# Two attention loops: mask and exponentials in place in PSUM, normalisation out of PSUM

## The chip, the core and the metric

The kernel runs on one core of a Trainium2 chip. The metric is the device time of one launch in microseconds (us); smaller is better. The core's engines are named as in the profile: PE (TensorE, matrix products and transposes), DVE (VectorE), ACT (ScalarE), POOL (GpSimd) and SP, which here only issues weight loads. PE writes into PSUM (eight banks of 512 fp32 per partition); DVE and ACT read and write PSUM and SBUF; POOL works in SBUF.

## What is computed

Two transformer blocks follow each other on 256 rows of width 1024: a depth-2 block (sparse attention, feed-forward, a gated linear recurrence, feed-forward) and a third layer (gated linear attention beside latent attention, then feed-forward). The change touches the two attentions. Both compute, for every head and every 128-row block of queries:

```python
# first: 16 heads of 64, 2 key heads, keys limited to the 64 best of an index score
logits = einsum('bqgrd,bqkgd->bqgrk', qg, k_sel) * (ATT_HEAD_DIM ** -0.5)
logits = where(valid, logits, -inf)
p = softmax(logits, axis=-1)
o = einsum('bqgrk,bqkgd->bqgrd', p, v_sel)
# second: 8 heads, key of 128 + 64 rotary, chunk mask
s = (einsum('bqhd,bkhd->bhqk', qn_b, k_nope) + einsum('bqhr,bkr->bhqk', qp_b, k_pe)) * scale
s = where(mask, s, -inf)
p = softmax(s, axis=-1)
o = einsum('bhqk,bkhd->bqhd', p, v)
```

The kernel expresses the choice of keys and the mask as a bias that is added to the logits (`sbias` in the first, `mbias` in the second: 0 or a very negative number).

## The kernel before

Every engine has its own program, written out in order; engines meet at semaphores wrapped in a class `Signal` (`up` counts a signal, `due` gives the next count to wait for, `seen` the last count waited for, `skip` passes some over). Nothing is reordered by a scheduler. Weights come as 168 tiles of 1 MB through a ring of six buffers: SP loads a tile, ACT rounds it to the high part `wh` (L347), POOL subtracts to get the low part `wl` (L351), and PE does three products per step (L367 to L369). A buffer is loaded again when PE is done with its tile.

Attention is written once, in three functions that run side by side: `attend_pe`, `attend_act` and `attend_dve`. The first attention (`dsa_*`) calls them with 8 pairs of heads, the second (`mla_*`) with 4. In what follows, loop 1 and loop 2 are these two calls. A pair's logits fill 384 columns of each of two banks, 0 and 1 for even pairs, 2 and 3 for odd ones (128 columns for the first block of queries, 256 for the second). For pair i:

- logits(i), PE: L734 and L735 in loop 1, L1927 and L1929 in loop 2, signal `lg_ps`.
- masked(i), DVE: L818 adds the bias, reads PSUM and writes the SBUF buffer `lg[i % 3]`, signal `lg_free`; L824 and L825 take the row maxima; L828 scales them, signal `nmx_ready`.
- exps(i), ACT: four exponentials with sums in place in `lg` (L793), signal `p_ready`.
- normalised(i), DVE: reciprocal (L834) and four multiplications in place in `lg` (L840), signal `pn_ready`.
- transposes(i), PE: six 128x128 transposes of `lg` into banks 4 and 5 (L778), signal `pt_ps`.
- copy of the transposes to SBUF, ACT (L801), signal `pts_done`.
- value(i), PE: products with the values into bank 6 or 7 (L742 to L744, or L1937 to L1939), signal `ot_ps`.
- outputs(i), ACT (L937 or L1985) and DVE (L1023 or L2040): high and low part of the result.

The order on each engine is fixed by these functions. PE: logits(0), logits(1), then for each i: logits(i+2), transposes(i), value(i-1). DVE: masked(0), masked(1), normalised(0), then for each i: masked(i+2), normalised(i+1), outputs(i-1). ACT: exps(0), exps(1), then for each i: copy(i), outputs(i-1), exps(i+2). Before logits(i+2), which overwrites the banks of pair i, PE waits for `lg_free` of pair i, that is, for L818 alone. `mla_pe` starts loop 2 after its own projections, and after either loop PE goes on with the output projection, tile after tile.

Of the kernel before, what the change touches and what calls it, by code (L numbers as in the profile page):

```python
# [11 lines left out]
ALU = mybir.AluOpType  # L12
# [6 lines left out]
P = 128  # L19
# [144 lines left out]
def build(nc, A, out, marks):  # L164
    ctx = ExitStack()
    with ctx:
        def sb(name, shape, dt=F32):
            return ctx.enter_context(nc.sbuf_tensor(name, shape, dt))

        def sem(name):  # L170
            return ctx.enter_context(nc.semaphore(name))
# [22 lines left out]
        small = sb("small", [P, 128])  # L194
# [9 lines left out]
        def cut(at, *shape):  # L204

            n = math.prod(shape)
            assert at + n <= ARENA
            ap = arena[:, at:at + n]
            if len(shape) == 2:
                ap = ap.rearrange("p (a b) -> p a b", a=shape[0])  # L210
            if len(shape) == 3:
                ap = ap.rearrange("p (a b c) -> p a b c", a=shape[0], b=shape[1])
            if len(shape) == 4:
                ap = ap.rearrange("p (a b c d) -> p a b c d", a=shape[0], b=shape[1], c=shape[2])
            return ap
# [21 lines left out]
        lg = [cut(at, 2, 3 * P) for at in (13216, 13984, 12288)]  # L237
# [38 lines left out]
        ps = ctx.enter_context(nc.psum_tensor("ps", [P, 8, 512], F32))  # L276
# [7 lines left out]
        act_step, dve_step, pool_step = Signal(sem("act_step")), Signal(sem("dve_step")), Signal(sem("pool_step"))  # L284

        def signals(names):
            return [Signal(sem(n)) for n in names.split()]
# [14 lines left out]
        iq_rot, iqt_ps, iqt_done, ix_ps, relu_done, q_copied, taken, best = signals(  # L302
            "iq_rot iqt_ps iqt_done ix_ps relu_done q_copied taken best")
        q_rot, qt_ps, qt_done, sel_done = signals("q_rot qt_ps qt_done sel_done")
        lg_ps, lg_free, nmx_ready, p_ready, pn_ready, pt_ps, pts_done, ot_ps, oh_done = signals(
            "lg_ps lg_free nmx_ready p_ready pn_ready pt_ps pts_done ot_ps oh_done")
        s_done, h_mul, h_ready = signals("s_done h_mul h_ready")


# [51 lines left out]
        V = nc.vector  # L361
# [277 lines left out]
        def dsa_pe(pe):  # L639
# [98 lines left out]
            def weighted(i, e, pt, last_of_pair):  # L738
# [5 lines left out]
                return mm(o[:, P:T], val[1], pt[:, 2 * P:3 * P], start=False, stop=True)  # L744

            attend_pe(pe, HEADS // 2, logits, weighted)
            pe.wait_ge(x_ready.sem, x_ready.due(pe, 2))
            for j in range(4):
# [7 lines left out]
        def attend_pe(pe, pairs, logits, weighted):  # L756
            def value(i):
                pe.wait_ge(pts_done.sem, pts_done.due(pe))
                if i >= 2:

                    pe.wait_ge(x_ready.sem, x_ready.due(pe))
                for e in range(2):
                    last = weighted(i, e, pts[:, i % 2, e, :], e)
                last.then_inc(ot_ps.sem, ot_ps.up())

            for i in range(2):
                logits(i).then_inc(lg_ps.sem, lg_ps.up())
            for i in range(pairs):
                if i + 2 < pairs:
                    pe.wait_ge(lg_free.sem, lg_free.due(pe))  # L770
                    logits(i + 2).then_inc(lg_ps.sem, lg_ps.up())
                pe.wait_ge(pn_ready.sem, pn_ready.due(pe))
                if i >= 1:

                    pe.wait_ge(pts_done.sem, pts_done.seen(pe) + 1)
                for e in range(2):
                    for c in range(3):
                        last = nc.tensor.transpose(ps[:, 4 + e, c * P:(c + 1) * P],  # L778
                                                   lg[i % 3][:, e, c * P:(c + 1) * P], ident[:])
                last.then_inc(pt_ps.sem, pt_ps.up())  # L780
                if i >= 1:
                    value(i - 1)
            value(pairs - 1)
            lg_free.skip(pe, 2)

        def attend_act(act, pairs, scale, outputs):
            def exps(i):
                act.wait_ge(nmx_ready.sem, nmx_ready.due(act))
                for e in range(2):
                    for t, (c0, c1) in enumerate(((0, P), (P, 3 * P))):  # L790
                        at = 8 + 8 * (i % 2) + 2 * e + t
                        x = lg[i % 3][:, e, c0:c1]
                        ins = nc.scalar.activation(x, x, ACT.Exp, bias=small[:, at + 4:at + 5], scale=scale,  # L793
                                                   accum_out=small[:, 16 + at:17 + at])
                ins.then_inc(p_ready.sem, p_ready.up())

            exps(0)
            exps(1)
            for i in range(pairs):
                act.wait_ge(pt_ps.sem, pt_ps.due(act))  # L800
                nc.scalar.activation(pts[:, i % 2, :, :], ps[:, 4:6, 0:3 * P], ACT.Copy  # L801
                ).then_inc(pts_done.sem, pts_done.up())
                if i >= 1:
                    act.wait_ge(ot_ps.sem, ot_ps.due(act))
                    outputs(i - 1)
                if i + 2 < pairs:
                    exps(i + 2)
            act.wait_ge(ot_ps.sem, ot_ps.due(act))
            outputs(pairs - 1)

        def attend_dve(dve, pairs, scale, bias, outputs):
            def masked(i):
                dve.wait_ge(lg_ps.sem, lg_ps.due(dve))
                x = lg[i % 3]
                if i >= 3:

                    dve.wait_ge(pt_ps.sem, pt_ps.seen(dve) + i - 2)
                V.tensor_tensor(x, ps[:, 2 * (i % 2):2 * (i % 2) + 2, 0:3 * P],  # L818
                                bias.unsqueeze(1).to_broadcast([P, 2, 3 * P]), ALU.add
                ).then_inc(lg_free.sem, lg_free.up())  # L820
                dve.wait_ge(lg_free.sem, lg_free.now())
                at = 8 + 8 * (i % 2)
                mx = small[:, at:at + 4].rearrange("p (e t) -> p e t", e=2)
                V.tensor_reduce(mx[:, :, 0], x[:, :, 0:P], AX.X, ALU.max)  # L824
                V.tensor_reduce(mx[:, :, 1], x[:, :, P:3 * P], AX.X, ALU.max  # L825
                ).then_inc(dve_step.sem, dve_step.up())
                dve.wait_ge(dve_step.sem, dve_step.now())
                V.tensor_scalar(small[:, at + 4:at + 8], small[:, at:at + 4], -scale, None, ALU.mult  # L828
                ).then_inc(nmx_ready.sem, nmx_ready.up())

            def normalised(i):
                dve.wait_ge(p_ready.sem, p_ready.due(dve))
                at = 24 + 8 * (i % 2)
                V.reciprocal(small[:, at + 4:at + 8], small[:, at:at + 4]).then_inc(dve_step.sem, dve_step.up())  # L834
                dve.wait_ge(dve_step.sem, dve_step.now())
                for e in range(2):
                    for t, (c0, c1) in enumerate(((0, P), (P, 3 * P))):
                        x = lg[i % 3][:, e, c0:c1]
                        w = at + 4 + 2 * e + t
                        ins = V.tensor_scalar(x, x, small[:, w:w + 1], None, ALU.mult)  # L840
                ins.then_inc(pn_ready.sem, pn_ready.up())

            masked(0)
            masked(1)
            normalised(0)
            for i in range(pairs):
                if i + 2 < pairs:
                    masked(i + 2)
                if i + 1 < pairs:
                    normalised(i + 1)  # L850
                if i >= 1:
                    dve.wait_ge(oh_done.sem, oh_done.due(dve))
                    outputs(i - 1)
            pt_ps.skip(dve, pairs)
            dve.wait_ge(oh_done.sem, oh_done.due(dve))
            outputs(pairs - 1)
# [1036 lines left out]
        def mla_pe(pe):  # L1893
# [39 lines left out]
            def weighted(i, e, pt, _):  # L1933
# [5 lines left out]
                return mm(o_[:, P:T], val[1], pt[:, 2 * P:3 * P], start=False, stop=True)  # L1939

            attend_pe(pe, MH // 2, logits, weighted)
            pe.wait_ge(x_ready.sem, x_ready.due(pe, 2))
            for j in range(4):
# [265 lines left out]
```

## Time and profile before

| | us |
|---|---|
| median of 3 runs | 1200.99 (1200.72 to 1201.28) |
| the profiled execution, its own time | 1200.21 |
| span of its trace | 1198.3 |
| loop 1 in the trace, first logits to last outputs | 62.84 to 104.53 |
| loop 2 in the trace, first logits to last outputs | 925.88 to 953.09 |

The trace covers one execution. PE is busy in 92% of the span. The loops are two short places where it is not the only one at work: in loop 1 DVE and ACT are nearly full, in loop 2 PE is.

### The profile page before, as it was taken

What the parts mean: (1) busy time and instruction counts of PE and PEld (TensorE: products, weight loads), DVE (VectorE), ACT (ScalarE), POOL (GpSimd) and SP (SyncE); (2) the same over time, 40 slices, a digit from 0 to 9 for tenths busy, and PEclk for the clock granted to TensorE, in tenths of its full rate; (3) what the DMA queues carried; (4) which work ended last, traced back from release to release, by engine and by line L of the source; (5) the groups of instructions that cost most, each with busy time, mean ns of one, the idle gap of its engine ahead of it and who ended that gap; (6) DMA issues with size and microseconds to landing.
All of it is one profiled execution on the core that took longest, in us unless ns stands there. A gap on an engine that the chain in (4) does not pass through costs nothing.

```text
span 1198.3 us, 15747 instructions
## 1 busy us (share of the span) xinstructions
PE 1105.0 (92%) x6630; PEld 961.8 (80%) x6630; DVE 468.6 (39%) x826; ACT 554.3 (46%) x746; POOL 818.6 (68%) x297
## 2 busy tenths in 40 slices
PE   7969999999999756899999999999887998999997
PEld 7857878888899645688888889999886896788886
DVE  4595311139606899731111041721245535111102
ACT  6663454353354564344434335355643534544430
POOL 4550399879498576359988848886575273898880
PEclk9989999999999975899999999999998999999999
DMA  9201655555365400175555535554344144655540
GB/s 360 98 10 40 247 205 176 185 194 184 141 234 188 141 1 1 55 272 184 189 195 177 176 141 193 193 177 142 109 149 164 36 141 158 227 195 176 182 169 36
DMA packets 27733, 186.94 MB, mean 156 GB/s; under 512 B 3200, under 2 KB 3456, under 8 KB 6288
## 3 DMA queue, kind: packets, MB, share of 16 engines
q1 hardware_dynamic: 25472, 179.32, 42.7%
q10 hardware_dynamic: 2192, 6.62, 1.8%
q8 instruction: 53, 0.87, 0.3%
q14 instruction: 16, 0.13, 0.0%
HBM read 184.88 MB, written 1.05 MB: 155 GB/s over the span
## 4 chain that ended last, share of the span: by engine, by line
PE 81%; DVE 12%; POOL 3%; ACT 3%; issue 1%; DMA 1%; SPq 0%; DVEq 0%; ACTq 0%
PE ps L367 25%; PE ps L369 24%; PE ps L368 24%; POOL wl L351 3%; DVE arena L1535 2%; DVE arena L1536 1%; PE ps L1199 1%; DVE arena L840 1%; PE ps L1929 1%; ACT wh L347 1%; DVE arena L1550 1%; DMA stage<-in_tiles 1%; PE ps L1064 1%; DVE arena L818 1%; DVE arena L1544 1%
## 5 line engine op out<-in xcount | busy, mean ns | idle before, releaser
L351 POOL TENSOR_TENSOR wl<-stage,wh 128x2048 fp32r<-128x2048 f32 x166 | 764.7, 4631 | 298.8 <-ACT wh L347 298.5
L347 ACT ACTIVATE wh<-stage 128x2048 fp32r<-128x2048 f32 (+1 forms) x168 | 318.3, 1906 | 87.9 <-DMA stage<-in_tiles 87.2
L367 PE MATMUL ps<-wh,xh 128*128 128x512 f32 (+1 forms) x776 | 293.7, 379 | 20.3 <-POOL wl L351 7.0
L369 PE MATMUL ps<-wh,xl 128*128 128x512 f32 (+1 forms) x776 | 288.0, 371 | 0.0
L368 PE MATMUL ps<-wl,xh 128*128 128x512 f32 (+1 forms) x776 | 287.6, 371 | 0.0
L367 PE MATMUL ps<-xh,wh 128*128 128x256 f32 x644 | 184.1, 286 | 8.6 <-DVE xl L1999 4.1
L367 PEld LDWEIGHTS ps<-wh,xh 128*128 128x128 f32 x776 | 146.8, 189 | 49.7 <-POOL wl L351 5.7
L368 PE MATMUL ps<-xl,wh 128*128 128x256 f32 x644 | 182.8, 284 | 0.0
L369 PE MATMUL ps<-xh,wl 128*128 128x256 f32 x644 | 182.7, 284 | 0.0
L369 PEld LDWEIGHTS ps<-wh,xl 128*128 128x128 f32 x776 | 146.6, 189 | 25.5
L368 PEld LDWEIGHTS ps<-wl,xh 128*128 128x128 f32 x776 | 146.9, 189 | 24.1 <-issue 0.5
L367 PEld LDWEIGHTS ps<-xh,wh 128*128 128x128 f32 x644 | 124.2, 193 | 10.8 <-DVE xl L1999 4.3
L1290 DVE TENSOR_TENSOR arena<-arena,ps 128x256 f32<-128x256 f32 x66 | 27.8, 421 | 251.0 <-ACT arena L1267 251.0
L368 PEld LDWEIGHTS ps<-xl,wh 128*128 128x128 f32 x644 | 124.2, 193 | 0.1
L369 PEld LDWEIGHTS ps<-xh,wl 128*128 128x128 f32 x644 | 124.2, 193 | 0.0
L367 PE MATMUL ps<-wh,hh 128*128 128x512 f32 x312 | 122.3, 392 | 0.6 <-DVE hl L961 0.6
L369 PE MATMUL ps<-wh,hl 128*128 128x512 f32 x312 | 121.5, 389 | 0.0
L368 PE MATMUL ps<-wl,hh 128*128 128x512 f32 x312 | 121.5, 389 | 0.0
L1267 ACT ACTIVATE arena<-ps 128x256 f32<-128x256 f32 x66 | 25.3, 383 | 186.6 <-PE ps L369 186.5
L367 PEld LDWEIGHTS ps<-wh,hh 128*128 128x128 f32 x312 | 58.6, 188 | 12.6 <-DVE hl L961 0.8
L369 PEld LDWEIGHTS ps<-wh,hl 128*128 128x128 f32 x312 | 58.6, 188 | 12.4
L368 PEld LDWEIGHTS ps<-wl,hh 128*128 128x128 f32 x312 | 58.6, 188 | 11.8
(348 smaller groups left out, 1143.2 us busy)
## 6 DMA issues: line engine op xcount, KB each, us to landing
stage<-in_tiles SPq DMA_DIRECT2D x167, 1024.0 KB, 4.9
arena<-in_ln_g ACTq DMA_DIRECT2D x4, 512.0 KB, 3.6
arena<-in_ln_b ACTq DMA_DIRECT2D x4, 512.0 KB, 5.2
arena<-in_x_t SPq DMA_DIRECT2D x2, 512.0 KB, 5.6
stage<-in_tiles SPq DMA_DIRECT2D x2, 512.0 KB, 7.3
x_res<-in_x SPq DMA_DIRECT2D x1, 1024.0 KB, 20.5
out<-x_res SPq DMA_DIRECT2D x4, 256.0 KB, 2.3
arena<-in_pre_mix_norm ACTq DMA_DIRECT2D x1, 512.0 KB, 6.7
```

What stands on the lines that cost most here:

```text
L347: nc.scalar.activation(wh[:, ring(n), part], stage[:, ring(n), part], ACT.Copy).then_inc(hi_done, 1)
L351: nc.gpsimd.tensor_tensor(wl[:, ring(n), :], stage[:, ring(n), :], wh[:, ring(n), :].bitcast(F32), ALU.subtract).then_inc(lo_done, 1)
L367: mm(out_, lh, rh, start=start, stop=False, skip_group_check=skip)
L368: mm(out_, lh, rl, start=False, stop=False, skip_group_check=skip)
L369: return mm(out_, ll, rh, start=False, stop=stop, skip_group_check=skip)
L818: V.tensor_tensor(x, ps[:, 2 * (i % 2):2 * (i % 2) + 2, 0:3 * P], bias.unsqueeze(1).to_broadcast([P, 2, 3 * P]), ALU.add).then_inc(lg_free ...
L840: ins = V.tensor_scalar(x, x, small[:, w:w + 1], None, ALU.mult)
L1064: last = nc.tensor.transpose(ps[:, bank + b, k * P:(k + 1) * P], src[:, t, c:c + P], ident[:])
L1199: last = nc.tensor.transpose(ps[:, TP + p % 2, o:o + P], hp[:, p % 2, t, f * P:(f + 1) * P], ident[:])
L1267: nc.scalar.activation(silu_g[:, p % 2, t, :], ps[:, pair_bank(G, p, t), 0:256], ACT.Silu).then_inc(s_done.sem, s_done.up())
L1290: V.tensor_tensor(hp[:, p % 2, t, :], silu_g[:, p % 2, t, :], ps[:, pair_bank(G, p, t), 256:512], ALU.mult).then_inc(h_mul.sem, h_mul.up())
L1535: V.tensor_tensor(y[:, :, 0:d], k_[:, :, 0:d], e[:, :, 0:d], ALU.mult)
```

## The change

Masking, maxima and exponentials stay in PSUM: the bias is added in place in the banks of the logits, the exponentials are taken in place there, and only the normalisation leaves PSUM, writing `lg[i % 3]`, which the transposes read. The signal `lg_free` is gone. PE now waits for `pn_ready` of pair i before logits(i+2), and DVE's wait for the transposes of pair i-3 moves from masked(i) to normalised(i). The diff, whole:

```diff
--- before.py
+++ after.py
@@ -302,8 +302,8 @@
         iq_rot, iqt_ps, iqt_done, ix_ps, relu_done, q_copied, taken, best = signals(
             "iq_rot iqt_ps iqt_done ix_ps relu_done q_copied taken best")
         q_rot, qt_ps, qt_done, sel_done = signals("q_rot qt_ps qt_done sel_done")
-        lg_ps, lg_free, nmx_ready, p_ready, pn_ready, pt_ps, pts_done, ot_ps, oh_done = signals(
-            "lg_ps lg_free nmx_ready p_ready pn_ready pt_ps pts_done ot_ps oh_done")
+        lg_ps, nmx_ready, p_ready, pn_ready, pt_ps, pts_done, ot_ps, oh_done = signals(
+            "lg_ps nmx_ready p_ready pn_ready pt_ps pts_done ot_ps oh_done")
         s_done, h_mul, h_ready = signals("s_done h_mul h_ready")
 
 
@@ -767,7 +767,7 @@
                 logits(i).then_inc(lg_ps.sem, lg_ps.up())
             for i in range(pairs):
                 if i + 2 < pairs:
-                    pe.wait_ge(lg_free.sem, lg_free.due(pe))
+                    pe.wait_ge(pn_ready.sem, pn_ready.seen(pe) + 1)
                     logits(i + 2).then_inc(lg_ps.sem, lg_ps.up())
                 pe.wait_ge(pn_ready.sem, pn_ready.due(pe))
                 if i >= 1:
@@ -781,7 +781,6 @@
                 if i >= 1:
                     value(i - 1)
             value(pairs - 1)
-            lg_free.skip(pe, 2)
 
         def attend_act(act, pairs, scale, outputs):
             def exps(i):
@@ -789,7 +788,7 @@
                 for e in range(2):
                     for t, (c0, c1) in enumerate(((0, P), (P, 3 * P))):
                         at = 8 + 8 * (i % 2) + 2 * e + t
-                        x = lg[i % 3][:, e, c0:c1]
+                        x = ps[:, 2 * (i % 2) + e, c0:c1]
                         ins = nc.scalar.activation(x, x, ACT.Exp, bias=small[:, at + 4:at + 5], scale=scale,
                                                    accum_out=small[:, 16 + at:17 + at])
                 ins.then_inc(p_ready.sem, p_ready.up())
@@ -811,14 +810,10 @@
         def attend_dve(dve, pairs, scale, bias, outputs):
             def masked(i):
                 dve.wait_ge(lg_ps.sem, lg_ps.due(dve))
-                x = lg[i % 3]
-                if i >= 3:
-
-                    dve.wait_ge(pt_ps.sem, pt_ps.seen(dve) + i - 2)
-                V.tensor_tensor(x, ps[:, 2 * (i % 2):2 * (i % 2) + 2, 0:3 * P],
-                                bias.unsqueeze(1).to_broadcast([P, 2, 3 * P]), ALU.add
-                ).then_inc(lg_free.sem, lg_free.up())
-                dve.wait_ge(lg_free.sem, lg_free.now())
+                x = ps[:, 2 * (i % 2):2 * (i % 2) + 2, 0:3 * P]
+                V.tensor_tensor(x, x, bias.unsqueeze(1).to_broadcast([P, 2, 3 * P]), ALU.add
+                ).then_inc(dve_step.sem, dve_step.up())
+                dve.wait_ge(dve_step.sem, dve_step.now())
                 at = 8 + 8 * (i % 2)
                 mx = small[:, at:at + 4].rearrange("p (e t) -> p e t", e=2)
                 V.tensor_reduce(mx[:, :, 0], x[:, :, 0:P], AX.X, ALU.max)
@@ -833,11 +828,14 @@
                 at = 24 + 8 * (i % 2)
                 V.reciprocal(small[:, at + 4:at + 8], small[:, at:at + 4]).then_inc(dve_step.sem, dve_step.up())
                 dve.wait_ge(dve_step.sem, dve_step.now())
+                if i >= 3:
+
+                    dve.wait_ge(pt_ps.sem, pt_ps.seen(dve) + i - 2)
                 for e in range(2):
                     for t, (c0, c1) in enumerate(((0, P), (P, 3 * P))):
-                        x = lg[i % 3][:, e, c0:c1]
                         w = at + 4 + 2 * e + t
-                        ins = V.tensor_scalar(x, x, small[:, w:w + 1], None, ALU.mult)
+                        ins = V.tensor_scalar(lg[i % 3][:, e, c0:c1], ps[:, 2 * (i % 2) + e, c0:c1],
+                                              small[:, w:w + 1], None, ALU.mult)
                 ins.then_inc(pn_ready.sem, pn_ready.up())
 
             masked(0)
```

No instruction is added or removed, and none moves within its engine's program; operands and waits change. The rows below are the engines' programs in order, with the semaphores each instruction waits for. PE, loop 1, from logits(2) through logits(3), before:

```order
L734 MATMUL ps<-arena 128x128 [waits lg_free]
L735 MATMUL ps<-arena 128x256
L734 MATMUL ps<-arena 128x128
L735 MATMUL ps<-arena 128x256
L778 MATMUL ps<-ident,arena 128x128 [waits pn_ready]
```

and after:

```order
L734 MATMUL ps<-arena 128x128 [waits pn_ready]
L735 MATMUL ps<-arena 128x256
L734 MATMUL ps<-arena 128x128
L735 MATMUL ps<-arena 128x256
L778 MATMUL ps<-ident,arena 128x128 [waits pn_ready]
```

The logits of a pair now stand behind the same signal as the transposes that follow them. DVE, loop 1, masked(3) and normalised(2), before:

```order
L818 TENSOR_TENSOR arena<-ps,sbias 128x768 [waits pt_ps,lg_ps]
L824 TENSOR_REDUCE small<-arena 128x2 [waits lg_free]
L825 TENSOR_REDUCE small<-arena 128x2
L828 TENSOR_SCALAR small<-small 128x4 [waits dve_step]
L834 RECIPROCAL small<-small 128x4 [waits p_ready]
L840 TENSOR_SCALAR arena<-arena,small 128x128 [waits dve_step]
L840 TENSOR_SCALAR arena<-arena,small 128x256
```

and after (line numbers are those of the changed kernel, some lines lower):

```order
L814 TENSOR_TENSOR ps<-ps,sbias 128x2x384 [waits lg_ps]
L819 TENSOR_REDUCE small<-ps 128x2 [waits dve_step]
L820 TENSOR_REDUCE small<-ps 128x2
L823 TENSOR_SCALAR small<-small 128x4 [waits dve_step]
L829 RECIPROCAL small<-small 128x4 [waits p_ready]
L837 TENSOR_SCALAR arena<-ps,small 128x128 [waits dve_step]
L837 TENSOR_SCALAR arena<-ps,small 128x256
```

`arena` is the SBUF region that holds `lg`, `ps` is PSUM. The sequence is the same; L818 turns from PSUM to SBUF into PSUM to PSUM, and L840 from SBUF to SBUF into PSUM to SBUF.

## Rows read from the trace of the kernel before

**Rows 1.** The page: span, and busy time of each engine (us, share of span, instructions).

```profile
span 1198.3 us, 15747 instructions
PE 1105.0 (92%) x6630; PEld 961.8 (80%) x6630; DVE 468.6 (39%) x826; ACT 554.3 (46%) x746; POOL 818.6 (68%) x297
```

**Rows 2.** Timeline, DVE, loop 1: start us, length us, line, operation, tiles, shapes.

```profile
84.61 0.95 DVE L818 TENSOR_TENSOR arena<-ps,sbias 128x768 f32<-128x768 f32 x1
...
86.64 0.17 DVE L828 TENSOR_SCALAR small<-small 128x4 f32<-128x4 f32 x1
86.72 0.17 DVE L834 RECIPROCAL small<-small 128x4 f32<-128x4 f32 x1
86.93 1.01 DVE L840 TENSOR_SCALAR arena<-arena,small 128x128 f32<-128x128 f32 x4
...
88.19 0.95 DVE L818 TENSOR_TENSOR arena<-ps,sbias 128x768 f32<-128x768 f32 x1
```

**Rows 3.** Timeline, PE, loop 1; columns as above, idle time before a row in brackets.

```profile
76.89 1.54 PE L778 MATMUL ps<-ident,arena 128*128 128x128 f32 x6 [9.87 <-DVE arena L840]
...
78.23 0.63 PE L734 MATMUL ps<-arena 128*128 128x128 f32 x2
...
79.93 1.06 PE L735 MATMUL ps<-arena 128*128 128x256 f32 x2
...
82.81 0.49 PE L734 MATMUL ps<-arena 128*128 128x128 f32 x2
...
83.79 0.60 PE L735 MATMUL ps<-arena 128*128 128x256 f32 x2
...
98.70 0.87 PE L778 MATMUL ps<-ident,arena 128*128 128x128 f32 x6 [1.62 <-DVE arena L840]
```

**Rows 4.** Timeline, ACT, loop 1: first and last row of exps(7).

```profile
97.56 0.40 ACT L793 ACTIVATE arena<-arena,small 128x128 f32<-128x128 f32 x1
...
99.23 0.19 ACT L793 ACTIVATION_READ_ACCUMULATOR arena<-arena,small 128x1 f32 x1
```

**Rows 5.** Timeline, POOL and DVE, 58 to 76 us; L1015 and L840 beside POOL.

```profile
58.04 17.99 POOL L351 TENSOR_TENSOR wl<-stage,wh 128x2048 fp32r<-128x2048 f32 x4
62.48 0.56 DVE L1015 TENSOR_SCALAR ps<-arena 128x384 f32<-128x384 f32 x1 [0.69 <-ACT arena L933]
...
71.51 0.17 DVE L834 RECIPROCAL small<-small 128x4 f32<-128x4 f32 x1
71.71 4.40 DVE L840 TENSOR_SCALAR arena<-arena,small 128x128 f32<-128x128 f32 x1
```

**Rows 6.** Groups of DVE instructions by form: count | busy us, mean ns of one.

```profile
L1886 DVE TENSOR_SCALAR arena<-ps,cst 128x256 f32<-128x256 f32 x5 | 2.1, 478 | 6.6 <-PE ps L1708 6.6
L840 DVE TENSOR_SCALAR arena<-arena,small 128x256 f32<-128x256 f32 x16 | 5.6, 347 | 0.0
```

**Rows 7.** Timeline, PE and DVE, loop 2.

```profile
925.88 0.46 PE L1927 MATMUL ps<-arena 128*128 128x128 f32 x2 [2.07 <-DVE small L2037]
...
930.08 0.96 DVE L818 TENSOR_TENSOR arena<-ps,mbias 128x768 f32<-128x768 f32 x1 [4.35 <-PE ps L1929]
...
936.13 0.17 DVE L834 RECIPROCAL small<-small 128x4 f32<-128x4 f32 x1
...
948.18 0.87 PE L778 MATMUL ps<-ident,arena 128*128 128x128 f32 x6
```

**Rows 8.** Stretches: us, busy us (x) of PE, PEld, DVE, ACT, POOL, granted clock, DMA.

```profile
68.00:70.00 2.00, 0.00 (x0) 0.00 (x0) 1.94 (x3) 1.03 (x6) 2.00 (x1) 1.00 0.00 0
70.00:72.00 2.00, 0.00 (x0) 0.00 (x0) 1.97 (x3) 0.37 (x2) 2.00 (x2) 0.74 0.00 0
...
80.00:82.00 2.00, 2.00 (x11) 1.54 (x11) 1.03 (x2) 1.18 (x7) 0.00 (x0) 0.70 0.00 0
...
84.00:97.00 13.00, 12.63 (x98) 9.54 (x96) 12.65 (x36) 11.13 (x37) 0.00 (x0) 1.00 0.01 2
...
436.00:482.00 46.00, 27.56 (x276) 21.37 (x276) 45.75 (x90) 22.90 (x68) 31.18 (x51) 0.61 0.00 1
```

## Prediction

> **What bounds the kernel now.** I read the page first: PE is busy in 92% of the span of 1198.3 us [rows 1], so the time is PE's work plus the places where PE waits. The two attention loops are such places, and they are read from the timelines.
>
> Loop 1 is bound by DVE. From one L818 to the next, 84.61 to 88.19, a pair takes 3.57 us, and DVE has no gap in it: masked from 84.61 to 86.72 (2.11), normalised from 86.72 to 87.94, the end of L840 at 86.93 + 1.01 (1.22), outputs the rest [rows 2]. PE is idle for the difference and nobody waits for its logits, since they were made one pair ahead. The loop starts badly: PE stands for 9.87 us, 67.02 to 76.89, until the first L840s are done [rows 3]. The first of them lasts 4.40 us, from 71.71 to 76.11, where POOL's run of four L351 ends at 76.03 [rows 5]. So the first normalisation waits for POOL.
>
> Loop 2 is bound by PE. The logits of a pair take 4.20 us from the first product to the start of DVE's L818 (925.88 to 930.08) [rows 7], and while they run, DVE and ACT finish the pair before.
>
> **Part 1, the first normalisation (a gain).** L840 read and wrote SBUF; it will read PSUM. Beside the same POOL run, L1015, the same kind of instruction with its output in PSUM, takes 0.56 us for 384 elements and does not wait [rows 5]. So I expect no wait. The reciprocal at 71.51 stays [rows 5]; normalisation then needs 1.22 us plus the dearer read below, 1.61, and PE starts 0.05 later, at 73.17, where it started at 76.89 [rows 3]. That is 3.7 us gained at the head of loop 1. If the wait stays, nothing is gained here; these are the two ends, and L1015 decides for the first.
>
> The Trainium skill, page "SBUF — State Buffer", section "Who interferes with whom", says that a DVE tensor_scalar from SBUF to SBUF in a two-port mode and a POOL instruction block each other for whole instructions, and that a DVE instruction with at most one SBUF operand outside these modes does not. By that rule the wait goes; L1015's row agrees, and the rival in which it stays loses weight.
>
> **Part 2, the dearer normalisation.** For 256 elements L840 takes 347 ns from SBUF, and L1886, the same operation with a scalar per partition, 478 ns from PSUM [rows 6]: 0.13 more, about what half of 256 elements costs at L818's pace (768 in 0.95 us, rows 2). For 128 elements I take half, 0.06. A normalisation has two of each: +0.39 us. The mask written back to PSUM, maxima read from PSUM and exponentials in PSUM have no row here in that form; L1886 shows no fixed cost of a PSUM read beyond the lost pace, so I take them as equal, with -0.1 to +0.2 us per pair as bounds (exponentials are off the path except at the end of a loop).
>
> The skill, page "VectorE: DVE Perf Modes", section on the trn2 errata, gives a fixed 120 cycles from PSUM against 58 from SBUF. An estimate from that page is +0.66 us per normalisation instead of +0.39, which over the ten or so normalisations on the path would add 2.7 us and give 1228. The rows show no such fixed part, and I stay with them.
>
> **Part 3, the new wait (the loss).** Before logits(i+2) PE waited for L818 of pair i; now it waits for the normalisation of pair i. In DVE's program masked(i+2) stands directly behind normalised(i) and outputs(i-2), and it needs logits(i+2). So DVE, which set the pace of loop 1, now stands while PE makes the logits, and behind it stand normalised(i+1), with PE's transposes waiting for that, and outputs(i-1). One turn from normalisation to normalisation, at full clock:
> - to PE and logits: 0.05, then 82.81 to 84.39, the end of L735 (1.58) [rows 3], then about 0.07 to DVE: 1.70;
> - masked: 2.11 [rows 2];
> - normalised: 1.22 + 0.39 = 1.61.
>
> Together 5.42 us instead of 3.57. ACT doesn't limit it: exps takes 1.86 us (97.56 to 99.42) [rows 4] and has a turn of time. There are six such turns, from normalised(0) to normalised(6). Its transposes start at 73.17 + 6 x 5.42 = 105.7; before, at 98.70 [rows 3]. The last pair keeps its distance: exps(7) may start 2.2 us after L818 starts (86.64 + 0.17 less 84.61) [rows 2], then 1.86, then 1.61. Loop 1 ends 7.0 us later, the 3.7 us of part 1 already in it.
>
> Loop 2: the reciprocal of normalised(0) stays at 936.13 [rows 7]; PE may start logits(2) at 936.13 + 1.61 + 0.05 = 937.79, having stood since about 934. The turn is 4.20 + 2.11 + 1.66 = 7.97: normalised(1) is ready at 945.76, normalised(2) at 953.73. For pair 3, PE must first make transposes(1) and value(0), ACT copies and puts out pair 0 and then takes exps(3), from about 952.65 to 954.5; normalised(3) is ready for PE at 956.2. Before, at 948.18 [rows 7]. Loop 2 ends 8.0 us later.
>
> Nothing behind the loops hides this: POOL and ACT have filled the six-tile ring before the loops' ends, and a longer loop can't fill it further. The waits cost 7.0 + 8.0 = 15.0 us.
>
> **Part 4, the clock.** After PE's last product at 67.02, the granted clock is 1.00 until 70 and 0.74 on average from 70 to 72, so it fell to the lower level (1.2 GHz) near 71; PE restarted at 76.89, and with 0.70 on average from 80 to 82 it rose to 2.4 GHz near 81.2 [rows 8]. At the low level a pair's logits took 78.23 to 80.99, 2.76 us [rows 3], 1.18 more than at full clock. The new kernel has PE stand from 67.0 to 73.2, so the clock falls again, and logits(2) and logits(3) run low: 2.4 us. After that PE works some 3.4 of 5.4 us. The nearest stretches are 84 to 97 us (97% busy, clock 1.00) and 436 to 482 (60% busy, clock 0.61 on average) [rows 8]. The share is that of the second, so I expect the clock to change back and forth: between 0 and 1.18 us for each of the other four, half taken, 2.4. In loop 2 PE stands 3.8 us before logits(2) and over 3 before logits(3), and low stretches after a restart last about 4.3 us (76.89 to 81.2), half of it lost: 2.15 twice, 4.3. Together 9.1 us, with bounds of 2 and 17 (all logits low: 6 x 1.18, and 2 x 3.9 and the end of loop 2).
>
> **Sum.** 1200.2 (the profiled execution, 0.8 under the median) + 15.0 + 9.1 = 1224.3; on the scale of the medians 1225.
>
> **The rivals.**
> - The clock stays up. The waits alone: 1201 + 15 = 1216, 1218 with one fall. Against it: the fall near 71 after 4 us without work. Chance 0.15.
> - The clock is low in most of both loops: 1201 + 15 + 15 = 1231. For it: 436 to 482, where it stays low for long in sparse work. Chance 0.10.
> - The first L840 still waits for POOL: 3.7 more at the head, 1228. Against it: L1015. Chance 0.07.
> - Faster or equal: the wait for the logits is hidden. If PE's logits cost DVE nothing in either loop, the 3.7 us of part 1 stay, less six dearer normalisations, 2.3 us: 1199.6, no change; if the normalisation isn't dearer either, 1197.3. It decides where the new wait is under 3.7 / 6 = 0.6 us per pair in loop 1 and nothing in loop 2; DVE's program has only outputs, 0.25 us (87.94 to 88.19) [rows 2], between the two. Chance 0.03 for each.
> - The change doesn't do what it says, the PSUM forms being so slow that DVE's own work sets everything: within the bounds of part 2 this is 1 to 2 us, inside the range.
>
> **How the numbers follow.** The forecast of waits and a clock that falls and returns has 0.62 and runs from 1220 to 1229. With its neighbours the range is 1214 to 1232. Faster by over 0.2% 0.03, within 0.2% 0.03, slower by over 0.2% 0.94; 0.2% is what a measurement of this kernel can tell from no change.
>
> **What would show it.** In the changed profile: the first normalisation's multiplications take about 0.3 to 0.5 us each with POOL still at work; L818's successor in loop 1 starts every 5.4 us or more, each time behind PE's L735, with over 1 us of idle DVE before it; PE has gaps in loop 2, ended by the normalisation; the granted clock is 0.5 in part of both. The forecast is wrong if the idle time before the masking stays near 0, if the first multiplication still ends with POOL's run, or if the clock is 1.00 through both loops.

## The result, and the profile after

| | before | after |
|---|---|---|
| median, same chip, 4 runs each | 1201.13 (1200.72 to 1201.28) | 1222.13 (1218.1 to 1223.3) |
| the profiled execution, its own time | 1200.21 | 1222.70 |
| span of its trace | 1198.3 | 1220.9 |
| loop 1, first logits to last outputs | 41.69 | 52.90 (62.79 to 115.69) |
| loop 2, first logits to last outputs | 27.21 | 38.33 (937.39 to 975.72) |

The changed kernel is slower: 1.0169 times the time before, with an interval of 1.0146 to 1.0193. The forecast was 1225 with a range of 1214 to 1232. The two loops hold nearly all of it: loop 1 is 11.2 us longer and loop 2 11.1, of 22.6 us in the span; the other 0.3 us lie between and behind them. The runs of a kernel can fall into two groups some 5 to 6 us apart (before, in the comparison of experiments 4 and 5: 1193.8 to 1195.7 and 1200.4 to 1201.6; experiment 4: 1210.1 to 1210.3 and 1214.7 to 1215.2), for a reason that stayed open, so a median can move by that much, and this is why rows and lengths from the traces stand beside the medians below.

The page of after, the lines of [rows 1]: the work is the same, and PE's busy time is 5.6 us higher. The stretches further down show where it grew: in both loops, at nearly the same number of products and a lower granted clock.

```profile
span 1220.9 us, 15747 instructions
PE 1110.6 (91%) x6630; PEld 966.1 (79%) x6630; DVE 469.1 (38%) x826; ACT 552.8 (45%) x746; POOL 818.5 (67%) x297
```

The line numbers move a little: L818 is now L814, L828 is L823, L834 is L829, L840 is L837, L793 is L792.

The head of loop 1, timeline of after (start us, length us, engine, line, operation, idle time and its releaser), POOL, DVE and PE; compare [rows 5] and the first row of [rows 3]:

```profile
57.98 17.97 POOL L351 TENSOR_TENSOR wl<-stage,wh 128x2048 fp32r<-128x2048 f32 x4
...
69.00 2.50 DVE L823 TENSOR_SCALAR small<-small 128x4 f32<-128x4 f32 x1
...
71.61 1.39 DVE L837 TENSOR_SCALAR arena<-ps,small 128x128 f32<-128x128 f32 x4
...
73.06 0.80 PE L734 MATMUL ps<-arena 128*128 128x128 f32 x2 [7.49 <-DVE arena L837]
```

POOL's run goes on to 75.95 as before. The first multiplications L837, four of them, take 1.39 us in all, where the first alone took 4.40. PE starts logits(2) at 73.06; 73.17 was forecast. The scaling L823 from SBUF to SBUF, on four elements per partition, still takes 2.50 us beside POOL. PE's 7.49 us of idle time began at 65.57, right after logits(1): in before logits(2) ran there at once, up to the 67.02 from which the prediction counted.

One turn of loop 1, timeline of after, PE and DVE:

```profile
91.96 0.49 PE L734 MATMUL ps<-arena 128*128 128x128 f32 x2 [2.09 <-DVE arena L837]
...
97.92 0.49 PE L734 MATMUL ps<-arena 128*128 128x128 f32 x2 [1.06 <-DVE arena L837]
...
99.54 0.97 DVE L814 TENSOR_TENSOR ps<-ps,sbias 128x768 f32<-128x768 f32 x1 [1.34 <-PE ps L735]
...
101.67 0.17 DVE L829 RECIPROCAL small<-small 128x4 f32<-128x4 f32 x1
101.88 1.39 DVE L837 TENSOR_SCALAR arena<-ps,small 128x128 f32<-128x128 f32 x4
...
103.33 0.49 PE L734 MATMUL ps<-arena 128*128 128x128 f32 x2 [2.10 <-DVE arena L837]
...
108.73 0.87 PE L778 MATMUL ps<-ident,arena 128*128 128x128 f32 x6 [2.10 <-DVE arena L837]
```

From 97.92 to 103.33 is a turn at full clock: logits to 99.54 (1.62), masked to 101.67 (2.13), normalised to 103.27 (1.60), 0.06 to PE. It is 5.41 us long, where DVE's round was 3.57 [rows 2]. Two rows with idle time show both halves of the new circle: at 99.54 DVE has stood 1.34 us for PE's L735, and at 103.33 PE has stood 2.10 us for DVE's L837. The transposes after the sixth turn start at 108.73, before at 98.70 [rows 3].

The waits of after between 62 and 116 us (engine, line, releaser: us in total, times, longest):

```profile
PE ps L734 <- DVE arena L837: 15.9, 6, 7.5
...
DVE ps L814 <- PE ps L735: 12.7, 7, 3.0
```

The line for L814 is what was forecast to appear: 12.7 us of idle DVE in seven waits for the logits. The first of them, 0.73 us for logits(0), was there before; the other six, 12.0 us, stand one in each turn. The line for L734 is the other half, PE's six waits for the normalisation.

Loop 2, timeline of after, PE and DVE; compare [rows 7]:

```profile
937.39 0.46 PE L1925 MATMUL ps<-arena 128*128 128x128 f32 x2 [2.05 <-DVE small L2035]
...
949.32 0.58 PE L1925 MATMUL ps<-arena 128*128 128x128 f32 x2 [3.83 <-DVE arena L837]
...
955.22 0.97 DVE L814 TENSOR_TENSOR ps<-ps,mbias 128x768 f32<-128x768 f32 x1 [5.96 <-PE ps L1927]
...
959.01 0.49 PE L1925 MATMUL ps<-arena 128*128 128x128 f32 x2 [3.17 <-DVE arena L837]
...
968.70 0.87 PE L778 MATMUL ps<-ident,arena 128*128 128x128 f32 x6 [1.83 <-DVE arena L837]
```

PE's gaps of 3.83 and 3.17 us before logits(2) and logits(3), both ended by the normalisation, were not there before. The third, 1.83 us before the transposes of pair 2, was there with 1.43 us and grew by the dearer normalisation. A turn takes 9.69 us (949.32 to 959.01 and from there to 968.70).

The stretches of after (us, then busy us and count of PE, PEld, DVE, ACT, POOL, then the granted clock, DMA share, GB/s); compare [rows 8]:

```profile
62.00:116.00 54.00, 35.12 (x218) 28.83 (x217) 35.88 (x83) 27.04 (x83) 13.95 (x4) 0.78 0.01 1
937.00:976.00 39.00, 28.37 (x170) 25.28 (x171) 17.43 (x41) 14.33 (x42) 4.73 (x2) 0.91 0.08 27
...
70.00:72.00 2.00, 0.00 (x0) 0.00 (x0) 1.97 (x4) 0.47 (x3) 2.00 (x2) 0.50 0.00 0
...
92.00:94.00 2.00, 2.00 (x9) 1.66 (x10) 0.24 (x1) 0.16 (x2) 0.00 (x0) 0.71 0.05 8
94.00:96.00 2.00, 2.00 (x11) 1.67 (x11) 1.83 (x3) 0.58 (x1) 0.00 (x0) 0.50 0.00 0
96.00:98.00 2.00, 0.94 (x12) 0.70 (x9) 1.93 (x8) 1.32 (x7) 0.00 (x0) 0.94 0.02 4
950.00:952.00 2.00, 2.00 (x8) 1.73 (x8) 0.00 (x0) 0.00 (x0) 0.00 (x0) 0.50 0.00 0
```

And of before, the two stretches of the loops:

```profile
62.00:105.00 43.00, 30.12 (x220) 24.32 (x219) 36.44 (x83) 28.29 (x83) 14.03 (x4) 0.88 0.01 2
925.00:953.00 28.00, 24.38 (x168) 22.50 (x168) 16.32 (x42) 14.96 (x42) 5.22 (x2) 1.00 0.09 36
```

The mean granted clock is 0.78 over loop 1 and 0.91 over loop 2, where it was 0.88 and 1.00. It falls to the lower level five times: in the gap at the head (and stays low until near 86), in the middle of loop 1, at its end (0.50 from 110 to 112), and in each of the two turns of loop 2 (the second: 0.50 from 960 to 962).

The groups of instructions in loop 1, after (count | busy us, mean ns of one | idle time), compare [rows 6]; the last line is of before, from loop 2, where POOL's run does not touch it:

```profile
L837 DVE TENSOR_SCALAR arena<-ps,small 128x256 f32<-128x256 f32 x16 | 7.6, 475 | 0.0
...
L792 ACT ACTIVATE ps<-ps,small 128x256 f32<-128x256 f32 x16 | 7.2, 448 | 0.0
...
L837 DVE TENSOR_SCALAR arena<-ps,small 128x128 f32<-128x128 f32 x16 | 5.5, 346 | 0.3
...
L840 DVE TENSOR_SCALAR arena<-arena,small 128x128 f32<-128x128 f32 x8 | 2.3, 284 | 0.1
```

From PSUM, L837 takes 475 ns for 256 elements, where L840 took 347, and 346 ns for 128, where L840 took 284. The exponentials are 45 ns shorter in PSUM (448 against 493 ns for 256 elements before), off the path.

### The profile page after: what moved, and what is told of

It reads as the page before. It is cut to its first block, busy times and chain, and to the rows that moved or that the text cites. A ratio compares the mean times of both kernels' runs of the same rounds, so it can differ in the third digit from the quotient of the medians.

```text
span 1220.9 us, 15747 instructions
## 1 busy us (share of the span) xinstructions
PE 1110.6 (91%) x6630; PEld 966.1 (79%) x6630; DVE 469.1 (38%) x826; ACT 552.8 (45%) x746; POOL 818.5 (67%) x297
## 4 chain that ended last, share of the span: by engine, by line
PE 81%; DVE 12%; POOL 3%; ACT 2%; issue 1%; DMA 1%; SPq 0%; DVEq 0%; ACTq 0%
PE ps L367 24%; PE ps L369 24%; PE ps L368 24%; POOL wl L351 3%; DVE arena L1533 2%; DVE arena L1534 1%; DVE arena L837 1%; PE ps L1197 1%; PE ps L1927 1%; DVE ps L814 1%; ACT wh L347 1%; DVE arena L1548 1%; DMA stage<-in_tiles 1%; PE ps L735 1%; PE ps L1925 1%
## 5 line engine op out<-in xcount | busy, mean ns | idle before, releaser
L367 PEld LDWEIGHTS ps<-wh,hh 128*128 128x128 f32 x312 | 58.6, 188 | 12.7 <-DVE hl L959 0.8
```

The source lines that it names most:

```text
L367: mm(out_, lh, rh, start=start, stop=False, skip_group_check=skip)
```

## The experiments

The theory: the new wait puts the logits of a pair into a circle with its masking and normalisation (waits, 15 us), and PE, standing more, loses clock (9 us). The rivals: the time comes from the PSUM operands; the clock costs nothing of its own; the forecast sum is right by two errors that cancel.

**Experiment 1, the wait alone.** The kernel before, with PE's new wait and nothing else; mask, exponentials and normalisation stay in SBUF.

```diff
-                    pe.wait_ge(lg_free.sem, lg_free.due(pe))
+                    pe.wait_ge(pn_ready.sem, pn_ready.seen(pe) + 1)
...
-            lg_free.skip(pe, 2)
```

> The kernel before with one edit: PE waits for the normalisation of pair i, not for the mask, ahead of logits(i+2). Data stay where they were. If the new wait is the cause of the loss: a turn of loop 1 takes 5.42 - 0.39 = 5.03 us at full clock instead of 3.57, six turns cost 8.8, with the head as before (transposes(0) near 76.9); loop 2 costs 8.0 less three cheaper normalisations, 6.8; the clock takes some 9 more: about 1225 us, more than the changed kernel. Rival, the price of PSUM operands (mask, maxima, exponentials in place) makes the loss: within 2 us of 1201.

Measured: 1220.58 (1219.7 to 1221.11) against 1199.42 for before (1194.65 to 1201.66), ratio 1.0182 [1.0149, 1.0214]. Timeline, PE:

```profile
76.68 0.80 PE L734 MATMUL ps<-arena 128*128 128x128 f32 x2 [11.23 <-DVE arena L839]
...
93.77 0.49 PE L734 MATMUL ps<-arena 128*128 128x128 f32 x2 [1.70 <-DVE arena L839]
...
98.77 0.49 PE L734 MATMUL ps<-arena 128*128 128x128 f32 x2 [1.69 <-DVE arena L839]
...
109.76 0.88 PE L778 MATMUL ps<-ident,arena 128*128 128x128 f32 x6 [1.06 <-DVE arena L839]
```

The wait alone brings a slowdown as large as the whole change's, 1.0182 against 1.0169. Loop 1, to PE's next weight product, is 11.6 us longer than before and loop 2 8.4 (11.2 and 11.1 in after); another 1.1 us lie between the loops. A turn at full clock is 5.00 us (93.77 to 98.77); in after it is 5.40, so the PSUM operands cost 0.40 per turn. The head is as in before, 76.68 [rows 3]. From the start of loop 1 after gains 3.75 us at the head (10.27 for 14.02) and loses 6 x 0.40 = 2.4 to the operands; of the rest, 0.2 goes to the clock in the turns and 0.7 behind the sixth turn (7.02 for 6.28), so that its loop 1 comes out only 0.4 shorter than this one. The rival with PSUM operands as the cause falls. The 1225 expected here was some 4 us too high (the profiled execution took 1221.11). The clock took less than the 9 us expected: in loop 2 it fell only once, early in the first turn (9.29 us); the second took 7.62, which is the full-clock value less the 0.40, so 1.7 us went to the clock there. In loop 1 the six turns took 33.08 us (76.68 to 109.76), six at 5.00 are 30.0, so 3.1 went to the clock in the turns.

**Experiment 2, the change in loop 2 only.** Loop 1 runs the functions of before, loop 2 those of after.

```diff
+        def old_attend_pe(pe, pairs, logits, value):
...
-            attend_pe(pe, HEADS // 2, ...)
+            old_attend_pe(pe, HEADS // 2, ...)
```

> Loop 1 as before, loop 2 as changed. If the two losses simply add: 1201 + 11 = 1212 us, all of it between the first logits and the last outputs of loop 2. If the loss of loop 1 shifts what loop 2 meets (weights, clock), another number: under 1208 or over 1216.

Measured: 1211.32 (1205.62 to 1212.77), ratio 1.0098 [1.0066, 1.013], in the same comparison as experiment 1. Timeline, PE, loop 2:

```profile
939.33 0.52 PE L2027 MATMUL ps<-arena 128*128 128x128 f32 x2 [3.83 <-DVE arena L837]
...
949.02 0.49 PE L2027 MATMUL ps<-arena 128*128 128x128 f32 x2 [3.17 <-DVE arena L837]
```

The gaps are those of after to the hundredth, and the loop to PE's next product is 38.39 us long against 27.26: +11.1, as in after. The losses of the two loops add, and nothing behind loop 2 takes any of it up: the span is 12.7 us longer than before, 11.1 of it in the loop and some 1.5 ahead of it (it starts at 927.40, before at 925.88). Where those 1.5 us come from stayed open, as with the 1.1 us of experiment 1.

**Experiment 3, the clock, first attempt.** After, with idle products (the kernel's `keep_warm`, a 128x128 fp32 product of the identity with itself) in PE's gaps.

```diff
                 logits(i).then_inc(lg_ps.sem, lg_ps.up())
+            keep_warm(6, 50 if pairs == 8 else 30)
...
+                if i + 2 < pairs:
+                    pe.wait_ge(pts_done.sem, pts_done.seen(pe) + 1)
+                    keep_warm(4 if i else 6, 13 if i and pairs == 8 else 20)
```

> The changed kernel with unused 128x128 products added on PE in its gaps: 50 (loop 1) or 30 (loop 2) after logits(1), then 20 behind transposes(0) and 13 (loop 1) or 20 (loop 2) behind each value. If the low clock is the second part of the loss: the granted clock stays at 1.00 through both loops, a turn of loop 1 takes 5.4 us each time, one of loop 2 8.0, and the time falls from 1222 to about 1215, with a smaller spread between runs. Rival, the clock costs nothing and the waits are all: 1222 or a little more, since some logits start behind the added products.

Measured: 1229.13 (1226.08 to 1232.09), ratio 1.0262 [1.0215, 1.0308]. Timeline, PE:

```profile
65.18 11.33 PE L637 MATMUL ps<-ident 128*128 128x128 f32 x100
76.34 0.39 PE L734 MATMUL ps<-arena 128*128 128x128 f32 x2
```

This run doesn't answer its question. The 50 products, two rows each, took 11.33 us, 0.227 us apiece, and made logits(2) start at 76.34, not 73.06; the later ones delayed every turn (6.14 us for 5.40 from the second on). The clock was 1.00 from 62 to 120 us, but I had paid for it with delay. It only priced the product.

**Experiment 4, the clock, second attempt.** The same, with counts that fit the gaps at 0.227 us apiece.

```diff
                 logits(i).then_inc(lg_ps.sem, lg_ps.up())
+            keep_warm(6, 30 if pairs == 8 else 16)
...
                 if i >= 1:
                     value(i - 1)
+                    if i + 2 < pairs:
+                        pe.wait_ge(pts_done.sem, pts_done.seen(pe) + 1)
+                        keep_warm(4, 8)
+                else:
+                    keep_warm(6, 12)
```

> The changed kernel with fewer unused products in PE's gaps, sized by e3_after_warm, where one took 0.227 us and they themselves held up the logits: 30 (loop 1) or 16 (loop 2) after logits(1), 12 behind transposes(0), 8 behind each later value. If the low clock is what the waits alone don't explain: granted clock 1.00 through both loops, 5.4 us per turn in loop 1 and 8.0 in loop 2, and 1214 to 1216 us. Rival, the clock costs nothing here: 1222.

Measured: 1212.5 (1210.07 to 1215.2), ratio 1.0124 [1.0094, 1.0154]; the profiled execution 1214.73, span 1212.9. After was not timed in the same comparison, and the two intervals overlap a little (1.0146 to 1.0193 and 1.0094 to 1.0154), so the answer is read from the traces. Stretches, then the timeline of PE:

```profile
62.00:120.00 58.00, 55.15 (x418) 48.63 (x417) 35.94 (x83) 26.99 (x83) 13.74 (x4) 1.00 0.06 19
936.00:976.00 40.00, 37.80 (x289) 35.83 (x288) 18.60 (x42) 16.73 (x43) 8.85 (x3) 1.00 0.11 30
```

```profile
65.15 6.86 PE L637 MATMUL ps<-ident 128*128 128x128 f32 x60
...
72.85 0.49 PE L734 MATMUL ps<-arena 128*128 128x128 f32 x2 [0.84 <-DVE arena L843]
...
78.25 0.49 PE L734 MATMUL ps<-arena 128*128 128x128 f32 x2 [0.49 <-DVE arena L843]
...
105.28 0.87 PE L779 MATMUL ps<-ident,arena 128*128 128x128 f32 x6
```

The clock is 1.00 through both loops and nothing is delayed: logits(2) starts 10.33 us into loop 1 (10.27 in after), and the six turns to 105.28 take 5.40 or 5.41 each. Loop 1 lasts 48.45 us and loop 2 34.99. So the change at full clock, its waits and operands, costs 6.76 + 7.78 = 14.5 us over before. What after has on top, 52.90 - 48.45 = 4.5 and 38.33 - 34.99 = 3.3, is the clock: 7.8 us. The two spans differ by 8.0. The rival in which the clock costs nothing falls; so does the one of two large errors that cancel.

**Experiment 5, the clock in the kernel before.** Before also runs loop 1 at a mean clock of 0.88. Idle products behind logits(2):

```diff
                     logits(i + 2).then_inc(lg_ps.sem, lg_ps.up())
+                    if pairs == 8 and i == 0:
+                        keep_warm(6, 36)
```

> The kernel before with 36 unused products behind logits(2) of loop 1, which fill PE's 9.87 us gap. The clock should stay at 1.00; DVE's masking of pair 3, which stood 0.95 us for slow logits, starts at once: 1 us less, 1200. If the low clock cost the kernel before more than that, 1198 or less; if nothing, 1201.

Measured: 1200.02 (1193.12 to 1201.04, 12 runs) against 1200.59 (17 runs), ratio 1.0006 [0.9984, 1.0028]. Stretch, then the timeline of PE and DVE, with one row of before:

```profile
62.00:105.00 43.00, 37.05 (x294) 31.44 (x294) 36.43 (x83) 28.07 (x83) 13.81 (x4) 1.00 0.04 11
```

```profile
66.61 8.20 PE L637 MATMUL ps<-ident 128*128 128x128 f32 x72
...
79.76 0.95 DVE L820 TENSOR_TENSOR arena<-ps,sbias 128x768 f32<-128x768 f32 x1
```

```profile
81.03 0.96 DVE L818 TENSOR_TENSOR arena<-ps,sbias 128x768 f32<-128x768 f32 x1 [0.95 <-PE ps L735]
```

The clock is full, and the masking of pair 3 starts at 79.76 where it started at 81.03. Loop 1 lasts 40.72 us instead of 41.69, and the profiled span is 1.1 us shorter (1197.2), but the comparison can't tell it from nothing. So by the traces the clock costs before about 1 us: its slow logits(3) made DVE stand 0.95 us (its row at 81.03), and otherwise DVE sets the pace of loop 1 and PE's slower products are hidden. In after PE is on the path, and slow logits lengthen a turn (5.96 us for 5.40 from 91.96). It follows that the 14.5 us of experiment 4 are counted from a kernel that itself loses 1 us to the clock: set against before at full clock, the change at full clock costs 15.5.

**Experiment 6, the useful half of the change.** Before, with only pair 0 of loop 1 treated: its exponentials go from SBUF into the still empty banks 4 and 5, and its normalisation reads them there. No wait changes.

```diff
                         x = lg[i % 3][:, e, c0:c1]
-                        ins = nc.scalar.activation(x, x, ACT.Exp, ...
+                        y = ps[:, 4 + e, c0:c1] if pairs == 8 and i == 0 else x
+                        ins = nc.scalar.activation(y, x, ACT.Exp, ...
...
-                        ins = V.tensor_scalar(x, x, small[:, w:w + 1], None, ALU.mult)
+                        ins = V.tensor_scalar(x, y, small[:, w:w + 1], None, ALU.mult)
```

> The kernel before, but in loop 1 the exponentials of pair 0 alone are written to PSUM, into the banks of the transposes, which are free then, and its normalisation reads them there. No wait is added. If the first L840 waits for POOL because it goes from SBUF to SBUF: the four multiplications end near 73.0, not 76.8; then the next small scaling (L828, near 75.1) waits for POOL until 76.0, so the second normalisation is some 2.8 us earlier than before: 1198.2 us. Rival, every DVE instruction beside POOL's run can be held: 1201.

Measured: 1197.0 (1195.7 to 1197.61) against 1200.12 (1199.33 to 1201.24), ratio 0.9971 [0.996, 0.9983]. Timeline, DVE and PE:

```profile
71.56 1.39 DVE L842 TENSOR_SCALAR arena<-ps,small 128x128 f32<-128x128 f32 x4
...
74.90 1.04 DVE L829 TENSOR_SCALAR small<-small 128x4 f32<-128x4 f32 x1
...
73.01 1.54 PE L778 MATMUL ps<-ident,arena 128*128 128x128 f32 x6 [6.13 <-DVE arena L842]
```

PE starts at 73.01, as in after (73.06): the head's gain comes from the operand, not from the rest of the change. By the trace it is kept nearly whole: 3.9 us at PE's start, 3.7 in loop 1 (37.98 us for 41.69) and 3.6 in the span; the medians differ by 3.1. A smaller hold is left: the scaling L829 of pair 2, a tensor_scalar from SBUF to SBUF, ends at 75.94, with POOL's run (75.91).

**Experiment 7, a version that beats both.** Experiment 6, with pairs 0 and 1 (banks 4 to 7), and with the scaling of the maxima of pairs 0 to 3 moved from DVE to ACT.

```diff
+                if pairs == 8 and i < 4:
+                    act.wait_ge(mx_ready.sem, mx_ready.due(act))
+                    at = 8 + 8 * (i % 2)
+                    nc.scalar.activation(small[:, at + 4:at + 8], small[:, at:at + 4], ACT.Copy, scale=-scale
+                    ).then_inc(act_step.sem, act_step.up())
...
+                        y = ps[:, 4 + 2 * i + e, c0:c1] if pairs == 8 and i < 2 else x
```

> The kernel before, with all that DVE does from SBUF to SBUF beside POOL's run taken away in loop 1: exponentials of pairs 0 and 1 into idle PSUM banks (4, 5 and 6, 7), and the small scaling of the maxima of pairs 0 to 3 on ACT. If POOL's hold on these instructions is all that the head of loop 1 waits for: transposes(0) start near 70.2 instead of 76.9, pairs follow every 3.6 us, and the time is about 1194 us, faster than both kernels. Rival, the waits at the head are hidden by something else (the weights, POOL's own run, which now ends at the same 76.0): 1198 to 1201.

Measured: 1193.67 (1192.91 to 1194.85) against 1200.12, ratio 0.9947 [0.9934, 0.9961]. Timeline, ACT, DVE and PE, and below it the scaling of pair 1 in before:

```profile
66.28 0.21 ACT L792 ACTIVATE small<-small 128x4 f32<-128x4 f32 x1 [0.50 <-DVE small L834]
...
68.63 1.39 DVE L853 TENSOR_SCALAR arena<-ps,small 128x128 f32<-128x128 f32 x4
...
70.08 0.88 PE L779 MATMUL ps<-ident,arena 128*128 128x128 f32 x6 [3.25 <-DVE arena L853]
```

```profile
69.07 2.52 DVE L828 TENSOR_SCALAR small<-small 128x4 f32<-128x4 f32 x1
```

The scaling takes 0.21 us on ACT where it took 2.52 beside POOL on DVE, transposes(0) start at 70.08 (76.89 before), and DVE keeps its pace of 3.57 (L827 at 81.20 and 84.77). Loop 1 ends at 97.54 instead of 104.53, 34.89 us long for 41.69, and the span is 6.4 us shorter, so the gain is where the edit is. It is faster than both kernels: by 0.5% than before, and, by the two ratios (0.9947 / 1.0169 = 0.978), by 2.2% than after.

## Why the prediction was right, and where it was off

**Bounds.** DVE for loop 1 and PE for loop 2: right. The losses sit where these two took turns working, and experiment 1 shows that taking away the lead of one pair is enough for it.

**Part 1.** Right: 73.06 against 73.17. The Trainium skill, page "SBUF — State Buffer", section "Who interferes with whom", lets a DVE instruction with at most one SBUF input, outside the two-port modes, run beside POOL. The trace agrees twice: L837, with its PSUM source, takes 1.39 us for four, and by contrast L823, a tensor_scalar from SBUF to SBUF, was held for 2.50 us.

**Part 2.** Right: +0.39 forecast, 0.38 from the rows (1.60 against 1.22), 0.40 from the turns (5.40 against 5.00). The estimate from the Trainium skill, page "VectorE: DVE Perf Modes", section on the trn2 errata (120 cycles from PSUM against 58), was +0.66; the measurement decides. The one size in L1886's row could not tell a fixed part from a lost pace; two sizes can, and 128 ns on 256 elements with 62 ns on 128 is lost pace.

**Part 3.** Right in kind, 0.5 us high: 15.0 forecast, 14.5 from experiment 4 (loop 1 6.8 for 7.0, loop 2 7.8 for 8.0), both counted from before as it is. The turns were 5.42 and 7.97, measured 5.40 and 8.02 (944.62 to 952.64 in experiment 4's trace). That nothing behind the loops hides it, experiment 2 shows for loop 2; for loop 1, loop 2 of after starts 11.5 us later (937.39 for 925.88).

**Part 4.** This term was mis-sized: 9.1 forecast, 7.8 measured, and the parts are further off than the sum. PE stood from 65.57, not from 67.0, since the new wait holds logits(2) too; the clock fell either way. In loop 1, 4.8 forecast and 4.5 measured, with another make-up: the two low turns lost 1.35 each (logits from 73.06 to DVE's start at 76.03, 2.97 us for 1.62), where I had 1.18; of the other four turns only one lost anything, 0.56, where I took 2.4 in all. In their place 1.3 us came from a stretch that I had not priced: behind the sixth turn (108.73 to 115.69, 6.96 us; 5.69 in experiment 4), where transposes and values of the last pairs ran in part at the lower clock. That 4.8 and 4.5 lie so close is luck: a midpoint that was too high made up for a stretch left out. In loop 2, 2.15 a turn was forecast and 1.7 measured: logits(2) took 5.9 us (949.32 to 955.22) for 4.2, since the clock was still at its upper level when PE restarted, fell only then, and was back before the last products of the pair (953.06 on). The 4.3 us of low clock after a restart, taken from before, was too long here, and at the head of loop 1 too short: there the clock stayed low from 73.06 to near 86.

**Sum and rivals.** 1200.2 + 14.5 + 7.8 is 1222.5, the profiled execution 1222.7. Of the 1.6 us between it and my sum of 1224.3, 1.3 are clock and 0.5 waits, less 0.3 outside the loops; the rest is rounding. On the scale of the medians, 1225 was forecast and 1222.1 measured. Of the rivals, "the clock stays up" named 1216; made true in experiment 4, it is 1214.7 in the profiled execution (1212.5 by the median). "The first normalisation waits for POOL" is refuted by the head's row, "the wait is hidden" by the idle DVE in every turn, and the low clock in most of both loops by the granted clock of 1.00 from 98 to 108 us and of 0.91 over loop 2.

## What to carry over

- An in-place step saves a buffer and lengthens its life: before working in PSUM in place, ask who waits for the bank. Here the SBUF copy cost nothing extra (the masking writes its result in any case), and it let the next logits run a pair ahead; without it three steps on two engines stand in one circle, and its length is their plain sum, which predicted the turn to 0.02 us in loop 1 and to 0.05 in loop 2.
- A new gap on PE is paid twice where PE is on the path, once as a wait and once as clock; price the second from rows at either level of the clock, and down to the last product behind the loop.
- Take the part of a change that pays and leave the part that costs: PSUM operands for pair 0, where the banks are free anyway, gave 3.1 us; with pair 1 treated too and the tiny scaling on another engine it was 6.5.

## What the hardware showed that I had not expected

- A DVE tensor_scalar from SBUF to SBUF on 128x4 elements, 0.17 us by itself, took 2.50 to 2.52 us beside POOL's run of 4.5 us subtractions (in before, after and experiment 6), while reductions and reciprocals, and multiplications with a PSUM source, took no longer than elsewhere. I had looked only at the large multiplication.
- The clock fell in loop 1 in the middle of turns with gaps of only 2.1 us: 0.71 and 0.50 from 92 to 96 us, with PE busy in that very stretch. In the next stretch it came back (0.94). The same turn without the gaps (experiment 4) kept 1.00.
- An idle fp32 product of 128x128 takes 0.227 us at full clock and shows as two rows; thirteen of them cost 3 us of PE's time, more than the gap of 2.1 us that they were to fill.
